# Seven programs by core number, with different shares of own columns and recurrence

### What does this kernel compute?

```python
proj = rmsnorm(x) @ w_in                      # 1024 -> 4 x 1024: x_a, x_b, g_a, g_b
c = causal_conv4(x_a)
r, i = sigmoid(c @ w_r + b_r), sigmoid(c @ w_i + b_i)       # 8 heads of 128
a = exp(8 * r * log_sigmoid(lam))
h[t] = a[t] * h[t-1] + sqrt(1 - a[t]**2) * i[t] * c[t]      # the recurrence
y_b = (pool_mean(x_b) - x_b) @ w_g * scale                  # windows 2, 4, 8, 16
x = x + (sigmoid(g_a) * (h @ w_br_a) + sigmoid(g_b) * (y_b @ w_br_b)) @ w_out
x = x + (silu(rmsnorm(x) @ w_g) * (rmsnorm(x) @ w_u)) @ w_down   # inner width 2816
y = rmsnorm(x)
```

### What was edited?

The constants of the one program become a class `Plan`, made once for each of seven groups of cores, and the body of the kernel becomes a function `program(plan, held)` that is called for each. A group is (number of cores, own columns, blocks, block width). Each engine reads the core's number and branches to its program. The recurrence of a core now ends at its own last token and begins at the first one, so its columns are blocks x width, less what the first block lacks: 628, 924, 1,194, 1,442, 1,668, 1,876 and 2,064. The number of matmuls in the own stage is the same on every core; their columns differ. The order of the jobs is built in the same way from the number of blocks.

Two buffers are moved: the tokens of block 1 get a view `early` of their own, which begins where `ra_odd` and `dm` begin (before, three quarters lay in `ra_odd` and one at the end of `ic`), and the hidden activations of the feed-forward get a third view, `hid`, over `ic`.

```diff
-OWN = (SEQ + DEC) // CORES
-NB = 5
-W = 416
-T = META + SEQ
-BEGIN = [T - (NB - b) * W if b else 0 for b in range(NB)]
-WIDTH = [T - (NB - 1) * W] + [W] * (NB - 1)
+class Plan:
+    def __init__(self, cores, own, ends, blocks, w):
+        self.cores, self.own, self.nb, self.w = cores, own, blocks, w
+        self.total = ends[cores[-1]]
+        self.begin = [self.total - (blocks - b) * w if b else 0 for b in range(blocks)]
+        self.width = [self.total - (blocks - 1) * w] + [w] * (blocks - 1)
+        self.nh = blocks * KT
+        self.quads = self.nh // 4
...
+GROUPS = ((2, 322, 2, 340), (1, 296, 3, 312), (1, 270, 3, 400), (1, 248, 4, 364), (1, 226, 4, 420), (1, 208, 5, 376), (1, 188, 5, 416))
+PLANS = plans()
...
+        def program(plan, held):
+            x = tile("x", [P, KT, W])
+            ra = tile("ra", [P, KT, W])
+            with nc.sbuf_tensor(f"hid{first}", [P, KT, W], f32r) as hid:
+                pass
+            ic = tile("ic", [P, KT, W])
+            xh, xl = tile("xh", [P, KT, W], f32r), tile("xl", [P, KT, W], f32r)
+            with nc.sbuf_tensor(f"ra_odd{first}", [P, KT, W], f32) as ra_odd:
+                pass
+            with nc.sbuf_tensor(f"early{first}", [P, 4, STRIP], f32) as early:
+                pass
+            dm = tile("dm", [P, plan.spare, PITCH], f32r)
...
+        def choose(engine, name):
+            here = engine.partition_id()
+            def among(first, last):
+                if last - first == 1:
+                    made[first][name](engine)
+                    return
+                middle = (first + last) // 2
+                with engine.If(here < PLANS[middle].cores[0]):
+                    among(first, middle)
+                with engine.Else():
+                    among(middle, last)
+            among(0, len(PLANS))
```

More of the change, by code:

```diff
@@ L54 @@
 MIXER = (("ga", 0, KT), *((s, k, k + 1) for k in range(KT) for s in ("gb", "xb")), ("a", 0, AHEAD), ("y", 0, KT), ("a", AHEAD, KT), ("b", 0, KT), ("o", 0, KT))
[L57 to L106, removed]
 EARLY = [("xa", k) for k in range(KT)]
@@ L114 @@
 NE = len(EARLY)
[L116 to L128, removed]
 def slot_of(name):
@@ L136, in slot_of, with cover, pe_order, gate @@
     return q % RING, LATER[q - RING] if q >= RING else ("xa", q)
[L140 to L153, removed]
+def cover(n):
+    return tuple(min(q * P, n - P) for q in range(4))
+class Plan:
[4 more added lines that the diff above has]
+        self.width = [self.total - (blocks - 1) * w] + [w] * (blocks - 1)
+        self.starts = {CORES - 1 - c: self.total - (ends[c] if c else own + META) for c in reversed(cores)}
+        self.nh = blocks * KT
+        self.quads = self.nh // 4
+        self.pitch = -(-own // 8) * 8
+        self.slots = KT * w // self.pitch
+        self.spare = max(2 * KT, 2 * (FT - 1) - 3 * self.slots, -(-KT * w // self.pitch))
+        self.inside = {2: {1: (("c1", 0),), 3: (("n1", 0),)}}
+        for p in range(2, self.quads, 2):
+            self.inside[4 * p] = {KT // 2 - 1: (("gate", 4 * p - 1),)}
+        for p in range(3, self.quads, 2):
+            self.inside[4 * p] = {KT // 2: (("gate", 4 * p - 2),)}
+            self.inside[4 * p + 1] = {2: (("gate", 4 * p - 1),)}
+        self.placed = {i for hooks in self.inside.values() for pairs in hooks.values() for kind, i in pairs if kind == "gate"}
+        self.order = self.pe_order(False)
+        self.job = {name: n for n, name in enumerate(self.order)}
+        self.bank = {name: n for n, name in enumerate(self.pe_order(True))}
+        self.raws = EARLY + [("t", b, q) for b in range(2, blocks) for q in range(4)] + LATER
+        self.raw_at = {name: n for n, name in enumerate(self.raws)}
+        self.after = {}
+        for name in LATER:
+            s, i = slot_of(name)[1]
+            self.after.setdefault(self.order[self.strip_end(s, i) - 1], []).append(AT[name])
+        self.freed = {self.quads - 1: range(self.nh - 8, self.nh - 6), self.quads: range(self.nh - 6, self.nh - 4)}
+    def pe_order(self, begun):
+        out = []
+        def gate(n):
+            return [("gr", n), ("gi", n)]
+        def project(n):
+            inner = []
+            for k, pairs in sorted(self.inside.get(n, {}).items()):
+                for kind, i in pairs:
+                    inner += gate(i) if kind == "gate" else [(kind, i)]
+            jobs = [("xa", n), ("xa", n + 1)] if n % KT == 0 else [("xa", n)] if n % KT > 1 else []
+            return jobs + inner if begun else inner + jobs
+        for n in range(5):
+            out += project(n)
+        out += gate(0) + gate(1) + project(5) + gate(2) + gate(3) + project(6) + project(7)
+        for p in range(2, self.quads + 1):
+            for n in range(4 * p - 4, 4 * p if p < self.quads else 4 * p - 2):
+                if n not in self.placed:
+                    out += gate(n)
+            if p < self.quads:
+                for n in range(4 * p, 4 * p + 4):
+                    out += project(n)
+        for s, first, last in MIXER:
+            for k in range(first, last):
+                if (s, k) == ("ga", 0 if begun else 1):
+                    out += gate(self.nh - 2) + gate(self.nh - 1)
+                out.append((s, k))
+        for f in range(FT):
+            out += [("g", f), ("u", f)]
+            if f == 0:
+                out.append(("n2", 0))
+        last, idle = [("n3", 0), ("n3", 1), ("n3", 2), ("r3", 0)], [("idle", 0)]
+        return out + [("dn", m) for m in range(KT)] + (idle + last if begun else last + idle)
+    def strip_end(self, s, i):
+        if s == "xa":
+            return self.job[("xa", (self.nb - 1) * KT + i)] + 1
+        if s == "pw":
+            return self.job[("y", 4 * i + 3)] + 1
+        if s == "d":
+            return self.job[("dn", (8 * i + 7) // FT)] + 1
+        return self.job[(s, i)] + 1
@@ new lines, in plans @@
+def plans():
+    made, first = [], 0
+    owns = [own for count, own, blocks, w in GROUPS for _ in range(count)]
+    ends = [META + sum(owns[:c + 1]) - (DEC if c else 0) for c in range(CORES)]
+    for count, own, blocks, w in GROUPS:
+        made.append(Plan(tuple(range(first, first + count)), own, ends, blocks, w))
+        first += count
+    return made
+GROUPS = ((2, 322, 2, 340), (1, 296, 3, 312), (1, 270, 3, 400), (1, 248, 4, 364), (1, 226, 4, 420), (1, 208, 5, 376), (1, 188, 5, 416))
@@ L156, in build @@
+PLANS = plans()
+NBS, WS, OWNS = (max(v) for v in zip(*((q.nb, q.w, q.own) for q in PLANS)))
 def build(nc, dx, dt, dw, dgw, deye, dcst, dtab, dinit, drow, dy, dst):
@@ L226, in build @@
         y_scaled, y_done, y_stored, state_stored = sem("y_scaled"), sem("y_done"), sem("y_stored"), sem("state_stored")
-        block = ctx.enter_context(nc.Block())
[L230 to L249, removed]
@@ new lines, in build @@
+        made = []
+        for plan in PLANS:
+            with ExitStack() as held:
+                made.append(program(plan, held))
+        block = ctx.enter_context(nc.Block())
+        def choose(engine, name):
[3 more added lines that the diff above has]
+                    made[first][name](engine)
+                    return
+                middle = (first + last) // 2
[4 more added lines that the diff above has]
+            among(0, len(PLANS))
@@ L307, in _ @@
[L307 to L331, removed]
-            norm_row(NB - 1)
-            for name in LATER:
-                raw(RAW_AT[name])
@@ L336, in _ @@
[L336 to L345 removed]
+            choose(sp, "sync")
@@ L448, in _ @@
-            for k in range(KT):
-                window_patch(k)
+            choose(pool, "gpsimd")
         @block.tensor
         def _(pe):
-            def free(name):
-                n = BANK[name]
-                if n >= 8:
-                    pe.wait_ge(drained[n % 8], n // 8)
-            def weights(name):
-                r = RAW_AT[name]
-                pe.wait_ge(raw_used[r % RAW], r // RAW + 1)
-                return strip(name)
-            def product(out, wh, wl, c, vh, vl, first, last):
-                for q, (wt, v) in enumerate(((wh, vh), (wh, vl), (wl, vh))):
-                    mm = nc.tensor.matmul(out, wt[:, c * P:(c + 1) * P], v, start=(first and q == 0), stop=(last and q == 2))
-                return mm
@@ L470, in hooks @@
-            def hooks(pairs):
-                for kind, n in pairs:
-                    {"gate": gates, "c1": token_sums, "n1": spread}[kind](n)
-            def full(name, w, vh, vl, count, before=(), inside=()):
-                wh, wl = weights(w)
-                free(name)
-                if not before and name[0] in ("xa", "g", "u"):
-                    for q, (wt, v) in enumerate(((wh, vh), (wl, vh), (wh, vl))):
-                        for k in range(KT):
-                            step = KT * q + k
-                            if step % 3 == 0:
-                                hooks(dict(inside).get(step // 3, ()))
```

(316 more changed lines are left out.)

1826 lines of the change are left out of this document (1074 added, 752 removed).

### What did one profiled run look like?

How to read it: one execution, slowest core, us unless ns; L and a number is a source line. 1 busy time by engine, 2 the same in 40 slices (tenths; PEclk the granted TensorE clock), 3 DMA queues, 4 the chain that set the end, 5 groups by cost and what they waited for, 6 DMA issues and landing times.

```text
span 596.7 us, 10838 instructions; the slowest of 8 cores (593.1 to 596.7 us)
## 1 busy us (share of the span) xinstructions
PE 585.3 (98%) x3988; PEld 555.7 (93%) x3988; DVE 474.1 (79%) x770; ACT 387.9 (65%) x603; POOL 77.7 (13%) x182
## 2 busy tenths in 40 slices
PE   8999999999999999999999999999999999999995
PEld 7988889889899898899999999999999999999995
DVE  5798999999999999997999989867666666644522
ACT  7569989978988977779655566646454444535410
POOL 5401011111021144400134200000000000000000
PEclk8999999999999999999999999999999999999998
DMA  8893701522410341064475578655555565545502
GB/s 242 249 241 90 186 14 45 126 61 59 60 70 1 33 125 43 31 208 146 144 216 202 179 219 244 208 176 171 195 192 187 178 180 189 189 128 165 183 1 73
DMA packets 28455, 84.23 MB, mean 141 GB/s; under 512 B 3828, under 2 KB 10100, under 8 KB 28276
## 3 DMA queue, kind: packets, MB, share of 16 engines
q1 hardware_dynamic: 27396, 81.94, 46.3%
q10 hardware_dynamic: 1008, 1.60, 0.8%
HBM read 82.38 MB, written 1.15 MB: 140 GB/s over the span
## 4 chain that ended last, share of the span: by engine, by line
PE 85%; DVE 4%; DMA 4%; ACT 4%; issue 2%; SPq 1%; DVEq 0%; ACTq 0%
PE ps L467 40%; PE ps L484 37%; PE ps L564 7%; DMA ic<-dt 3%; DMA wraw<-dw 1%; DVE ra L1091 1%; ACT xh L681 1%; DVE xl L967 1%; DVE ra L1163 1%; ACT L726 0%; DVE ic L1024 0%; SPq L321 0%; DVE ring L1157 0%; ACT ra L728 0%; ACT ra L739 0%
## 5 line engine op out<-in xcount | busy, mean ns | idle before, releaser
L467 PE MATMUL ps<-xh,ring 128*128 128x260 f32 (+3 forms) x808 | 160.2, 302 | 0.1
L959 DVE TENSOR_TENSOR ring<-wraw,ring 128x1024 fp32r<-128x1024 f32 x122 | 147.1, 1217 | 16.5 <-ACT ring L671 16.4
L671 ACT ACTIVATE ring<-wraw 128x1024 fp32r<-128x1024 f32 x122 | 125.8, 1048 | 17.1 <-DMA wraw<-dw 17.0
L467 PEld LDWEIGHTS ps<-xh,ring 128*128 128x128 f32 x808 | 127.0, 189 | 2.4 <-issue 1.8
L467 PE MATMUL ps<-xl,ring 128*128 128x260 f32 (+3 forms) x476 | 118.7, 296 | 0.0
L484 PE MATMUL ps<-xh,ring 128*128 128x416 f32 (+1 forms) x480 | 100.7, 358 | 0.0
L484 PEld LDWEIGHTS ps<-xh,ring 128*128 128x128 f32 x480 | 89.1, 188 | 4.9 <-issue 3.8
L484 PE MATMUL ps<-yh,ring 128*128 128x260 f32 x688 | 89.2, 281 | 0.0
L484 PEld LDWEIGHTS ps<-yh,ring 128*128 128x128 f32 x688 | 85.0, 188 | 0.1
L467 PEld LDWEIGHTS ps<-xl,ring 128*128 128x128 f32 x476 | 80.8, 189 | 1.9 <-issue 1.4
L1024 DVE SCALAR_TENSOR_TENSOR ic<-tb,cst,ic 128x416 f32<-128x416 f32 (+1 forms) x120 | 77.2, 643 | 4.0 <-DVE ic L1024 0.5
(11 more groups left out here) (175 smaller groups left out, 734.2 us busy)
## 6 DMA issues: line engine op xcount, KB each, us to landing
wraw<-dw SPq DMA_DIRECT2D x122, 512.0 KB
x<-dx SPq DMA_DIRECT2D x32, 208.0 KB, 7.7
wraw<-dt SPq DMA_DIRECT2D x12, 416.0 KB
ra_odd<-dt SPq DMA_DIRECT2D x3, 416.0 KB
x<-dx SPq DMA_DIRECT2D x6, 200.0 KB, 8.8
gw<-dgw SPq DMA_DIRECT2D x1, 1024.0 KB, 9.5
rstd<-drow SPq DMA_DIRECT2D x4, 208.0 KB, 5.4
dy<-ic ACTq DMA_DIRECT2D x2, 260.0 KB, 2.5
```

The costliest lines, as they stand in the source:

```text
L467: mm = nc.tensor.matmul(out, wt[:, c * P:(c + 1) * P], v, start=(first and q == 0), stop=(last and q == 2))
L671: A(strip(STRIPS[n])[0], wraw[:, r % RAW, :], ACT.Copy).then_inc(w_hi, 1)
L959: V.tensor_tensor(lo, wraw[:, r % RAW, :], hi.bitcast(f32), SUB).then_inc(raw_used[r % RAW], 1)
```

### How fast was the old version?

| | before |
|---|---|
| time, median of 3 | 597.91 us (597.27 to 598.35) |
| profiled execution, slowest core | 596.7 us (cores 593.1 to 596.7) |
| PE (TensorE matmul) busy | 585.3 us, 98% |
| PEld (TensorE weight load) busy | 555.7 us, 93% |
| DVE (VectorE) busy | 474.1 us, 79% |
| ACT (ScalarE) busy | 387.9 us, 65% |
| DMA | 84.23 MB, mean 141 GB/s |

### What happened to the run time?

The edit cost 1.3% of the run time.

The changed kernel takes 605.94 us (605.02 to 606.84, four runs) against 597.88 us (597.27 to 598.35, four runs): 1.0134 times as long, interval 1.0119 to 1.0148. It is slower by 1.3 per cent, a small loss but clear of the noise. Here are the spans of its cores; before, all lay between 593.1 and 596.7 us.

The account below looks back on a forecast made before the run. The prediction took the matrix engine as the bound: on core 7, 256 us of recurrence, 309 us of own matmuls and a 9 us tail made 574 us, less about 1 us, so 573 us, range 555 to 594.

Parts of the forecast that it names:

- Core 6 ends some 21 us sooner than core 7: Recurrence stage of core 6: 1,876 columns at 0.114 us each, so it ends some 21 us before core 7.
- the transfers fit: Weight strips: splits on VectorE and the transfers fit into 24 x 0.111 = 2.7 us a strip.
- Finding the program by core number adds a microsecond or two: Dispatch: each core finding its program by core number adds a microsecond or two.
- The floor of 111 ns per matmul: Own stage: each matmul's own weight load keeps it at 111 ns on every core under about 240 columns.
- Core 7 needs 256 + 309 + 9 us: Core 7: unchanged recurrence 256 us, 2,784 own matmuls at 0.111 us making 309, tail 9; 574 us, less about 1.
- Core 0 needs 503 us and is not last: Core 0, 322 own columns at about 0.147 us: about 85 + 409 + 9 = 503 us, not last.
- The strongest way to the other side: Own stage: split-weight loads already at their 119 ns floor, core 7 gains nothing and pays dispatch, 600 us; slower had 0.09.

### Why the prediction of 573 us was wrong

The forecast was 573 us (555 to 594), faster. The change measured 605.94 us against 597.88 us, slower. The main cause of the loss is the token transfers of core 6. Its blocks are 376 columns wide, so each transfer has 94 rows, and these ran on 2 of the 16 DMA engines, at a DMA share of 0.13 and 52 GB/s, where the core with 104 rows had 241 to 295 GB/s. Core 6 waited 29.58 us for the tokens of its second block and 19.48 us for a row of norms that was issued behind the next such transfers, and ended at 603.2 us. With two unused rows added to those transfers alone it ended at 570.2 us and the kernel took 590.71 us, 1.2 per cent faster than before. That is still 18 us above 573 us, and turning the branches round, told below, took 16.7 us of them off. The Trainium skill's page "DMA: Bandwidth & Descriptors", section "Why a DMA increments its semaphore by 16 and not by 1", says that the number of engines is the largest one up to 16 that divides the slowest dimension (of more than one element) of both sides; by that rule 94 rows go to 2 engines and 96 to 16, and the trace agrees (0.13 is 2 of 16).

**Core 6 ends some 21 us sooner than core 7: wrong, and this step made the forecast miss.** It counted only columns of recurrence. Token transfers had no term of their own ("the transfers fit" was reckoned for strips of weights), though the change gave each core another row count. Core 6 ended 14.5 us after core 7. With 96 rows it ended 18.0 us before core 7 (570.2 and 588.2 us), but not for its columns alone: some 6 us of that are the one Else that core 7 has more. With the branches turned round, when core 7 had none and core 6 one, it ended 4.7 us before. So the shorter recurrence was worth less than 21 us even without the starved transfers, some 12 us by the first of these runs and 8 us by the second (estimates: 18.0 less 6, and 4.7 plus the 2.9 us by which its first transfer came after that of core 7).

**"Finding the program by core number adds a microsecond or two": mis-sized about tenfold.** No row stood behind that figure. Each branch that was not fallen through (an Else) on the way to a program cost an engine 3 to 6 us of issue, and core 7, with the longest recurrence, had three: 3.95, 5.79 and 6.04 us, 16 us together, and its recurrence stage ran 17.8 us late. With the work of before on every core, seven copies of the program and the branches between them put core 7 from 596.3 to 616.0 us. With the branches turned round, so that core 7 takes none (and 96 rows on core 6), the kernel took 574.05 us, against 590.71 us with the rows alone. The Trainium skill's page "Runtime: NRT & Kernel Launch", section "Instruction fetch mechanics", says that a taken branch to a page that is not loaded waits for a fetch by DMA; the trace agrees in part. On core 7, between 6 and 18 us and so almost wholly before its first transfer at 16.54 us, the DMA engines already move 15 to 16 GB/s, and its two queues of the kind "instruction" carry 81 packets where those of before carried 51. With the work of before it is 80 packets on core 7 and 60 on core 0, which has no Else. That each stretch lasts as long as its fetch is not shown.

**The floor of 111 ns per matmul: right.** It was read from weight loads for matmuls of one column, 0.110 to 0.114 us apart. Measured: 111.6 to 111.7 ns at 188, 208 and 226 columns alike, 114.2 at 248, 135.8 at 296, 148.9 at 322. This is why core 7 gained so little from losing 72 of its 260 columns. On the line through the last two of these, (148.9 - 135.8) / 26 = 0.504 ns a column, 188 columns would take 81 ns; the floor takes back 2,784 x 30 ns = 84 us of that. The Trainium skill's page "TensorE: Matmul & The Clock Gate", section "LDWEIGHTS (loading the stationary operand)", gives a load as the weight's columns / 1.2 ns, by which 128 columns would take an estimated 107 ns; the traces show 111.6 ns from one to the next, somewhat more.

**Core 7 needs 256 + 309 + 9 us, for its recurrence, its own matmuls and its tail: right but for the start.** After the change its matmuls ran until 521.76 + 58.96 = 580.7 us and it ended at 588.7 us; less the 17.8 us by which its recurrence was late that is 571 us. With no Else on its way (and 96 rows on core 6) its matmuls were done at 560.1 us, where 565 us was forecast, and it ended at 571.3 us. That the kernel then took 574.05 us, so near 573, is partly luck: the matmuls were done 5 us sooner than forecast and the tail behind them was 2 us longer, 11.2 us instead of 9, and that is another kernel than the one forecast.

**Core 0 needs 503 us and is not last: the second half right, the first 30 us short.** It took 533.7 us. Its own matmuls cost 148.9 ns and not 147, some 5 us in all; most of the rest is its recurrence stage. The group of own matmuls begins at 108 us where 85 us was forecast, with a wait of 20.07 us for tokens that come in 85 rows (core 4 of before waited 16.00 us for its own). Whether the row count does that was not tried.

The strongest way to the other side, a floor of 119 ns that gives core 7 nothing, did not happen: the kernel was slower for the token transfers, which had no price, and the branches, priced at a microsecond or two. Both had to go before it took about what was forecast.

### What carries over to other kernels?

When work is shared out unevenly, every size that the shares decide must be looked at, not only those in the sum: here a block width of 376 made transfers of 94 rows, and a share that was to save 21 us of TensorE lost 33 us to them. Two more rows to a transfer, which nobody reads, took those 33 us back. Balance against the measured time of a matmul at each width, not against columns: here a split-precision matmul with its own weights cost 111.6 to 111.7 ns at 226 columns and at 188, so taking the last 38 columns from a core bought nothing in its matmuls. If programs are chosen by core number, let the core that ends last reach its program without an Else; that was worth 16.9 us here.

### What was not expected of the hardware?

- A branch that is not fallen through cost 3 to 6 us (3.95, 5.79 and 6.04 us in a row on core 7; 3.23 and 4.45 us on core 3), and seven copies of one program, all with the work of before, made even the cores without one 5.5 and 7.0 us slower, of which, on the core with 7.0 us, 3.9 us lay behind the last product.
- Two rows more made the token transfers faster: 52 GB/s in the stretch from 40 to 50 us with 94 rows, 242 to 296 GB/s with 96.
- One starved stage also cost clock: on core 6 TensorE did nothing from 55 to 70 us, and the granted clock was 0.50 from 60 to 75 us, the lower of its two levels (1.2 of 2.4 GHz). With 96 rows the mean clock of that core went from 0.967 to 0.994.
